# A hybrid decoder layer on eight cores: adaLN weights by blocks of output columns, and the first q and k products block by block

## The chip, the cores and the metric

The kernel runs on all 8 cores of one Trainium2 chip. Each core does 2 of the 16 sequences, 32 chunks of 128 positions, with no traffic between cores. The metric is device time in microseconds (us) of the slowest core, the median of several runs; lower is better.

## What is computed

```python
shift, scale, gate = split(silu(c) @ w_ada + b_ada)           # w_ada (1024, 3072)
h = rmsnorm(x, g_pre) * (1 + scale) + shift                   # per sequence
gu, gv, gg, rq, rk, rv, rg = split(h @ w_in)                  # w_in (1024, 3584), 7 groups of 512
y_gmlp = gu * (tril(w_s) @ LN(gv) + b) * silu(gg)             # in chunks of 128 positions, 4 groups
q, k = rotary(rq), rotary(rk) * 128**-0.5                     # 4 heads of 128
y_ret = GN(((q k^T) * decay) v + q state * decay) * silu(rg)  # state carried from chunk to chunk
y = rmsnorm(concat(y_gmlp, y_ret) @ w_out, g_post)
return x + gate * y
```

x is (16, 2048, 1024) in float32. The chunk products are bfloat16. The score of a sequence's position 0 with itself is computed apart in float32, as the q and k of that one row (four sums, one per head), and put into the masked scores.

## The kernel before, in words

The instructions of each engine are written out by hand in the order in which it runs them, with semaphore waits between engines. TensorE (PE) does the products, ScalarE (ACT) and VectorE (DVE) empty PSUM, GpSimd (POOL) does rotations, powers and residual sums. SyncE (SP) issues the float32 loads and stores. POOL's queue issues the loads that cast float32 to bfloat16 on the way.

The program has a head, in which chunks 0 to 2 (`N0` = 3) are worked on side by side while the weights arrive, and then a steady loop over chunks 3 to 31. Only the head is of interest here. In it:

- **w_ada.** POOL loads eight blocks of 128 contraction rows, columns 0 to 2047 (shift and scale; L286), into four buffers of `stage`. For each block PE does 16 small products (L494) that add to the same 16 groups of two PSUM columns (one per sequence), so shift and scale are complete only after the eighth. DVE then forms shT, gsT and Lq (L1002 to L1013).
- **Chunks 0 to 2.** SP loads x (L201), ACT sums the squares (L692) and scales the rows (L698), PE transposes them into p4 (L409), and ACT (L709) and DVE (L886) write hT = transposed x * gs + sh, half of the chunk each.
- **The first position.** `first_q0k0` (L486) multiplies Lq (position 0 of both sequences, the stationary operand, 128x2) with the float32 rows of rq and rk (moving, 128x512), 16 products. Those rows are eight float32 blocks `wq_stage` loaded by SP (L232). DVE multiplies q with k on two partitions and sums per head (L1022 to L1029). A small transfer takes the second sequence's result to partition 0 (L242).
- **q and k.** DVE casts the eight blocks to bfloat16 (L1017). After all eight PE does q and k of chunk 0, 1 and 2 one after the other (`qk_`, L418), 16 products each. `rot_cos`, `rot_sin` (L934, L938) and POOL's `rot` (L316, L317) rotate each chunk; they share At and Bt, so the chunks follow one another.
- **The other groups.** Once block 4 of wq has landed, POOL issues the five other groups of w_in (L279), then the gate columns of w_ada (L357) and half of w_out (L360). v, gv, rg, gg and u follow on PE with `project` (L418). ACT scales the other half of w_out (`wo`, L770).

Of the kernel before, what the change touches and what calls it, by code (L numbers as in the profile page):

```python
# [18 lines left out]
O_GU, O_GV, O_GG, O_RQ, O_RK, O_RV, O_RG = 0, 512, 1024, 1536, 2048, 2560, 3072  # L19
# [25 lines left out]
def build_program():  # L45
# [3 lines left out]
    wada_d = dt_in("w_ada", [D, 3 * D])  # L49
    win_d = dt_in("w_in", [D, PW])  # L50
# [11 lines left out]
    with es:  # L62
        sb = lambda name, shape, dt=F32: es.enter_context(nc.sbuf_tensor(name, list(shape), dt))
        w_in = sb("w_in_sb", [128, 8, PW], BF16)
# [129 lines left out]
        def _(e):  # L194
# [55 lines left out]
            load(xb[0][:], x_d[0:128, :], "xb0")  # L250
# [25 lines left out]
        def _(e):  # L276
            def wload(dst, src, c0, width, sem):
                for kk in range(2):
                    e.dma_start(out=dst[:, kk * 4:(kk + 1) * 4, c0:c0 + width],  # L279
                                in_=src[kk * 512:(kk + 1) * 512, c0:c0 + width].rearrange("(k p) c -> p k c", p=128)  # L280
                                ).then_inc(d_[sem], 16)

            for k in range(8):
# [60 lines left out]
            for c in range(N0):  # L344
                rs(c)
# [823 lines left out]
```

## Time and profile before

| | before |
|---|---|
| median of 3 runs | 653.68 us (653.49 to 676.96) |
| profiled execution, span of the slowest core (core 4) | 652.1 us |
| spans of the eight cores | 648.7 to 652.1 us |
| PE busy | 577.0 us, 88% |
| DVE, ACT, POOL busy | 383.0, 363.5, 373.6 us |
| PE busy from 0 to 38 us | 4.5 us |

A row of the timeline gives start, duration, engine, line, operation, output <- inputs, shapes and the count of instructions merged in it; in brackets stands how long the engine was idle before it and what released it. LDWEIGHTS (PEld) loads the stationary operand, MATMUL streams the moving one; a float32 product appears as two of each. Traffic in GB/s counts bytes as written, so a casting load reads twice what it counts.

### The profile page before, as it was taken

What the parts mean: (1) busy time and instruction counts of PE and PEld (TensorE: products, weight loads), DVE (VectorE), ACT (ScalarE), POOL (GpSimd) and SP (SyncE); (2) the same over time, 40 slices, a digit from 0 to 9 for tenths busy, and PEclk for the clock granted to TensorE, in tenths of its full rate; (3) what the DMA queues carried; (4) which work ended last, traced back from release to release, by engine and by line L of the source; (5) the groups of instructions that cost most, each with busy time, mean ns of one, the idle gap of its engine ahead of it and who ended that gap; (6) DMA issues with size and microseconds to landing.
All of it is one profiled execution on the core that took longest, in us unless ns stands there. A gap on an engine that the chain in (4) does not pass through costs nothing.

```text
span 652.1 us, 12612 instructions; the slowest of 8 cores (648.7 to 652.1 us)
## 1 busy us (share of the span) xinstructions
PE 577.0 (88%) x3207; PEld 279.2 (43%) x3266; DVE 383.0 (59%) x1134; ACT 363.5 (56%) x830; POOL 373.6 (57%) x502
## 2 busy tenths in 40 slices
PE   0169777798979999999999999999999999999983
PEld 0123334453434444444444444444444444444531
DVE  1036543674647766686558555855585558556545
ACT  2134047553653766666666666676667666765332
POOL 1126263542674666666666666666676666666641
PEclk9999889988999999999999999999999999999978
DMA  8999999523444655566555555455555554443224
GB/s 135 192 309 219 197 191 180 172 82 81 104 125 97 146 146 135 134 137 146 146 146 130 140 128 157 130 146 137 144 138 146 147 146 114 113 115 95 81 84 161
DMA packets 112013, 92.53 MB, mean 142 GB/s; under 512 B 89800, under 2 KB 95304, under 8 KB 111944
## 3 DMA queue, kind: packets, MB, share of 16 engines
q1 hardware_dynamic: 103928, 79.15, 46.2%
q0 software_dynamic: 8016, 12.58, 13.1%
q8 instruction: 28, 0.46, 0.3%
q14 instruction: 41, 0.34, 0.2%
HBM read 65.76 MB, written 16.78 MB: 127 GB/s over the span
## 4 chain that ended last, share of the span: by engine, by line
PE 69%; DVE 8%; POOL 7%; DMA 7%; issue 6%; ACT 2%; DVEq 0%; POOLq 0%; ACTq 0%; SPq 0%
PE pr L418 19%; PE pq L418 14%; PE pq L479 14%; PE p L418 13%; DMA stage<-w_ada 5%; PE pq L486 2%; DVE tmpz L987 2%; DMA qkT<-qk 1%; POOL qk L317 1%; POOL qk L316 1%; PE p L465 1%; POOL lnr L300 1%; DVE y L923 1%; PE pr L436 1%; PE pr L479 1%
## 5 line engine op out<-in xcount | busy, mean ns | idle before, releaser
L418 PE MATMUL pr<-w_in_sb,hT 128*128 128x512 bf16 x739 | 173.3, 382 | 1.4 <-issue 0.4
L418 PE MATMUL p<-w_in_sb,hT 128*128 128x512 bf16 x503 | 123.2, 389 | 0.9
L418 PE MATMUL pq<-w_in_sb,hT 128*128 128x512 bf16 x500 | 115.5, 382 | 3.8 <-DVE tmpz L987 2.3
L418 PEld LDWEIGHTS pr<-w_in_sb,hT 128*128 128x128 bf16 x760 | 74.0, 98 | 90.7 <-issue 5.6
L479 PE MATMUL pq<-w_out_sb,yT 128*128 128x512 bf16 x473 | 108.1, 379 | 2.2 <-DVE tmpz L987 1.8
L297 POOL TENSOR_TENSOR lnr<-lnmv,eps 128x4 f32<-128x4 f32 x32 | 6.4, 201 | 136.0 <-DVE lnmv L896 136.0
L730 ACT ACTIVATE vh<-pr,lnb,lnr 128x128 f32<-128x128 f32 x120 | 45.1, 456 | 67.1 <-POOL lnb L302 67.1
L709 ACT ACTIVATE hT<-hT,shT,gsT 128x128 bf16<-128x128 bf16 x200 | 79.6, 492 | 0.0
L978 DVE TENSOR_SCALAR zra<-zss 128x1 f32<-128x1 f32 x32 | 6.8, 213 | 120.1 <-ACT junk L764 120.1
L418 PEld LDWEIGHTS pq<-w_in_sb,hT 128*128 128x128 bf16 x512 | 48.2, 98 | 59.1 <-issue 5.1
L764 ACT ACTIVATE junk<-pq 128x512 bf16<-128x512 f32 x60 | 35.8, 597 | 66.9 <-PE pq L479 66.8
L479 PEld LDWEIGHTS pq<-w_out_sb,yT 128*128 128x128 bf16 x480 | 46.8, 98 | 58.7 <-issue 2.3
L418 PEld LDWEIGHTS p<-w_in_sb,hT 128*128 128x128 bf16 x520 | 49.1, 100 | 49.6 <-issue 4.3
L342 POOL TENSOR_TENSOR xb<-xb,tmpz 128x1024 f32<-128x1024 f32 x28 | 66.0, 2356 | 2.8 <-DVE tmpz L987 2.8
L739 ACT ACTIVATE onb<-p,gnb,gnr 128x128 bf16<-128x128 f32 x128 | 48.1, 457 | 21.2 <-POOL gnb L326 20.0
L333 POOL TENSOR_TENSOR y<-onb,srg 128x512 bf16<-128x512 bf16 x32 | 37.2, 1164 | 34.2 <-ACT onb L739 31.9
L698 ACT ACTIVATE xsb<-xf,rstd 128x1024 bf16<-128x1024 f32 x32 | 36.8, 1153 | 14.5 <-POOL rstd L292 14.5
L308 POOL TENSOR_TENSOR vln<-vh,lngB 128x512 bf16<-128x512 f32 x32 | 40.7, 1272 | 6.9 <-ACT vh L730 5.5
L316 POOL TENSOR_TENSOR qk<-At,Bt 128x512 bf16<-128x512 f32 x32 | 40.6, 1269 | 5.5 <-DVE Bt L938 5.5
L692 ACT ACTIVATE junk<-xf 128x1024 bf16<-128x1024 f32 x32 | 33.9, 1058 | 15.1 <-DMA xf<-x 15.1
L317 POOL TENSOR_TENSOR qk<-At,Bt 128x512 bf16<-128x512 f32 x32 | 42.2, 1318 | 0.0
L923 DVE SCALAR_TENSOR_TENSOR y<-p,cpk_sb,ug 128x128 bf16<-128x128 f32 x124 | 34.9, 345 | 7.9 <-DVE ug L916 7.3
(136 smaller groups left out, 815.8 us busy)
## 6 DMA issues: line engine op xcount, KB each, us to landing
xf<-x SPq DMA_DIRECT2D x32, 512.0 KB, 4.6
xb<-x SPq DMA_DIRECT2D x32, 512.0 KB, 3.5
out<-xb SPq DMA_DIRECT2D x32, 512.0 KB, 2.6
w_in_sb<-w_in POOLq DMA_DIRECT2D x10, 512.0 KB, 28.7
stage<-w_ada POOLq DMA_DIRECT2D x8, 512.0 KB, 13.5
stage<-w_ada POOLq DMA_DIRECT2D x2, 1024.0 KB, 52.8
xb<-w_in SPq DMA_DIRECT2D x3, 512.0 KB, 12.1
gp<-w_in SPq DMA_DIRECT2D x2, 512.0 KB, 15.0
```

Source lines behind the costliest of these rows:

```text
L308: e.tensor_tensor(out=vln[c % 2][:], in0=vh[:], in1=lngB[:], op=ALU.mult).then_inc(s_["pool_ln"], 1)
L316: e.tensor_tensor(out=q4[:, :, 0, :], in0=A4[:, :, 0, :], in1=B4[:, :, 0, :], op=ALU.subtract)
L317: e.tensor_tensor(out=q4[:, :, 1, :], in0=A4[:, :, 1, :], in1=B4[:, :, 1, :], op=ALU.add).then_inc(s_["pool_rot"], 1)
L333: e.tensor_tensor(out=y[g % 2][:, 512:1024], in0=onb[:], in1=srg[g % 2][:], op=ALU.mult).then_inc(s_["pool_yr"], 1)
L342: e.tensor_tensor(out=xb[c % 3][:], in0=xb[c % 3][:], in1=tmpz[:], op=ALU.add).then_inc(s_["pool_res"], 1)
L418: ins = e.matmul(ps, lhsT=hT[c % 3][:, k, :], rhs=w_in[:, k, col0:col0 + 512], start=(k == 0), stop=(k == 7))
L479: ins = e.matmul(b_z(c)[:, half * 512:(half + 1) * 512], lhsT=yT[c % 3][:, k * 128:(k + 1) * 128], rhs=w_out[:, k, half * 512:(half + 1) * ...
L698: e.activation(out=xsb[c % 2][:], in_=xf[c % 3][:], func=AF.Copy, scale=rstd[:, c % NX:c % NX + 1]).then_inc(s_["act_xs"], 1)
L709: ins = e.activation(out=hT[c % 3][:, k, :], in_=src, func=AF.Identity, scale=gsT[:, k, b:b + 1], bias=shT[:, k, b:b + 1])
L730: ins = e.activation(out=vh[:, qs], in_=b_gv(c)[:, qs], func=AF.Identity, scale=lnr[c % 2][:, q:q + 1], bias=lnb[c % 2][:, q:q + 1])
L739: ins = e.activation(out=onb[:, hs], in_=p7[:, hs], func=AF.Identity, scale=gnr[g % 2][:, h:h + 1], bias=gnb[g % 2][:, h:h + 1])
L923: ins = e.scalar_tensor_tensor(out=y[c % 2][:, qs], in0=b_mix(c)[:, qs], scalar=bsT[:, q:q + 1], in1=ug[:, qs], op0=ALU.add, op1=ALU.mult)
```

## The change

Six things are changed, all in the head:

1. On the host w_ada is laid out so that a block k holds, for each of the 128 partitions, the weights of output columns 128k to 128k+127 of shift and of scale, for all eight contraction blocks. One block now gives the complete shift and scale of model block k (`ada`, 16 products). DVE turns them into shT and gsT of that block (`shift_scale`).
2. The transposed chunks 0 to 2 are copied unscaled into hT (`raw`) and scaled in place per block (`modulate`, three chunks), which also makes Lq of the block. PE transposes them into p7; ACT's halves of hT for these chunks are gone.
3. q and k of the three chunks are accumulated together, one model block at a time, in three PSUM pairs (`first_qk`: 6 products per block).
4. `first_q0k0` has the operands exchanged: the float32 weights are stationary (128x128, eight products per block), Lq (two columns) moves. The two partitions' work and the small transfer go; one product with ones sums over the partitions.
5. The weights lie in DRAM in longer rows: the groups of w_in in rows of 8 KB per transfer and partition (2 KB before), the gate columns in 16 KB (4 KB before), q and k columns as an array of their own.
6. Issues and small pieces move: SP issues x of chunks 1 and 2 and the eight wq blocks without a wait, x of chunks 3 to 7 later; ACT's square sums and scalings of chunks 3 to 5 come between `gg` of chunks 0 to 2; `wo(0)` and `wo(1)` go into the first pass of the loop.

```diff
@@ SP @@
-            e.wait_ge(s_["pe_ada"], 3)
             front(1)
-            e.wait_ge(s_["pe_ada"], 5)
             front(2)
-            e.wait_ge(s_["pe_ada"], 6)
             for k in range(8):
-                load(wq_stage[k], win_d[k * 128:(k + 1) * 128, O_RQ:O_RQ + 1024], f"wq{k}")
+                load(wq_stage[k], wqk_d[k * 128:(k + 1) * 128, :], f"wq{k}")
...
+            e.wait_ge(d_["w_rg"], 32)
             front(3)
+            e.wait_ge(d_["w_gg"], 32)
             front(4)
+            qk_transpose(2)
+            e.wait_ge(d_["w_gu"], 32)
             front(5)
-            front(6)
-            front(7)
-            e.wait_ge(s_["dve_s4"], 3)
-            load(s4b[:], s4[1:2, :], "s4")
-            e.wait_ge(d_["w_gg"], 32)
             for k in range(4):
-                if k == 2:
-                    qk_transpose(2)
                 if k >= 2:
                     e.wait_ge(s_["act_wo"], k - 1)
                 load(wo_stage[k % 2][:], wout_d[(4 + k) * 128:(5 + k) * 128, :], f"wo{k % 2}")
+                if k == 1:
+                    front(6)
+                    front(7)
@@ POOL @@
+            for k in range(4):
+                wada(k)
...
-            e.wait_ge(d_["wq4"], 16)
...
+            rs(0)
+            wada(4)
+            rs(1)
+            wada(5)
+            rs(2)
+            wada(6)
+            wada(7)
+            e.wait_ge(d_["wq5"], 16)
@@ PE @@
+            def ada(k):
+                e.wait_ge(d_[f"wa{k % 4}"], 16 * (k // 4 + 1))
+                if k > 0:
+                    e.wait_ge(s_["dve_gs"], 2 * k)
+                for t in range(2):
+                    for kk in range(8):
+                        ins = e.matmul(p4[:, t * 16 + 2 * k:t * 16 + 2 * k + 2], lhsT=wa_stage[k % 4][:, kk * 256 + t * 128:kk * 256 + (t + 1) * 128],
+                                       rhs=cTb[:, kk, :], start=(t == 0 and kk == 0), stop=(t == 1 and kk == 7))
+                ins.then_inc(s_["pe_ada"], 1)
+
+            def first_qk(k):
+                e.wait_ge(s_["dve_hm"], k + 1)
+                e.wait_ge(s_["dve_cast"], k + 1)
+                for c in range(N0):
+                    for half in range(2):
+                        ins = e.matmul(b_qk(c)[:, half * 512:(half + 1) * 512], lhsT=hT[c][:, k, :], rhs=w_in[:, O_RQ + half, k, :],
+                                       start=(k == 0), stop=(k == 7))
+                    if k == 7:
+                        ins.then_inc(s_["pe_k"], 1)
+
             def first_q0k0(k):
                 e.wait_ge(d_[f"wq{k}"], 16)
-                for half in range(2):
-                    ins = e.matmul(pq[0:NB, half * 512:(half + 1) * 512], lhsT=Lq[:, k, :], rhs=wq_stage[k][:, half * 512:(half + 1) * 512],
-                                   start=(k == 0), stop=(k == 7))
+                e.wait_ge(s_["dve_lq"], k + 1)
+                for j in range(8):
+                    ins = e.matmul(p7[:, 2 * j:2 * j + 2], lhsT=wq_stage[k][:, j * 128:(j + 1) * 128], rhs=Lq[:, k, :],
+                                   start=(k == 0 and j == 0), stop=(k == 7 and j == 7))
                 ins.then_inc(s_["pe_q0"], 1)
...
+            ada(0)
+            x_transpose(0)
+            x_transpose(1)
+            ada(1)
+            x_transpose(2)
+            e.wait_ge(s_["dve_r0"], 1)
             for k in range(8):
...
+                first_qk(k)
                 first_q0k0(k)
-                if k in (1, 3):
-                    e.wait_ge(s_["dve_hT"], k // 2 + 1)
-                    x_transpose(k // 2 + 1)
-
-            e.wait_ge(s_["dve_cast"], 8)
-            qk_(0)
-            e.wait_ge(s_["dve_q0"], 1)
-            qk_(1)
+                if k + 2 < 8:
+                    ada(k + 2)
...
@@ ACT @@
+            sq(0)
+            sq(1)
+            xs(0)
+            sq(2)
+            xs(1)
+            xs(2)
             table(0)
-            sq(0)
-            xs(0)
-            sq(1)
-            xs(1)
-            sq(2)
-            hT_half(0)
-            xs(2)
-            hT_half(1)
-            hT_half(2)
-            sq(3)
-            sq(4)
-            xs(3)
-            xs(4)
-            sq(5)
...
             s_bf(1)
             rg(2)
+            sq(3)
             gg(0)
+            xs(3)
             gg(1)
+            sq(4)
             gg(2)
-            wo(0)
+            xs(4)
             hT_half(3)
-            wo(1)
             yT_(0)
             yT_(1)
+            sq(5)
@@ DVE @@
+            def raw(c):
+                e.wait_ge(s_["pe_xT"], c + 1)
+                e.tensor_copy(out=hT[c][:].rearrange("p k t -> p (k t)"), in_=p7.bitcast(BF16)).then_inc(s_["dve_raw"], 1)
+
+            def shift_scale(k):
+                e.wait_ge(s_["pe_ada"], k + 1)
+                e.tensor_scalar(out=shT[:, k, :], in0=p4[:, 2 * k:2 * k + 2], scalar1=baT[:, k:k + 1], scalar2=None, op0=ALU.add).then_inc(s_["dve_gs"], 1)
+                e.tensor_scalar(out=gsT[:, k, :], in0=p4[:, 16 + 2 * k:18 + 2 * k], scalar1=baP[:, k:k + 1], scalar2=gpre[:, k:k + 1],
+                                op0=ALU.add, op1=ALU.mult).then_inc(s_["dve_gs"], 1)
+                e.wait_ge(s_["dve_gs"], 2 * k + 2)
+
+            def modulate(k):
+                if k == 0:
+                    e.wait_ge(s_["dve_raw"], N0)
+                for c in range(N0):
+                    ins = e.tensor_scalar(out=hT[c][:, k, :], in0=hT[c][:, k, :], scalar1=gsT[:, k, 0:1], scalar2=shT[:, k, 0:1],
+                                          op0=ALU.mult, op1=ALU.add)
+                ins.then_inc(s_["dve_hm"], 1)
+                e.tensor_tensor(out=Lt[:], in0=x0n[:, k, :], in1=gsT[:, k, :], op=ALU.mult).then_inc(s_["dve_x0"], 1)
+                e.wait_ge(s_["dve_x0"], k + 2)
+                e.tensor_tensor(out=Lq[:, k, :], in0=Lt[:], in1=shT[:, k, :], op=ALU.add).then_inc(s_["dve_lq"], 1)
+
+            def cast(k):
+                e.wait_ge(d_[f"wq{k}"], 16)
+                e.tensor_copy(out=w_in[:, O_RQ:O_RK + 1, k, :], in_=wq_stage[k].rearrange("p (g c) -> p g c", g=2)).then_inc(s_["dve_cast"], 1)
+
             rt(0)
             rt(1)
+            shift_scale(0)
+            raw(0)
             rt(2)
...
-            hT_half(0)
+            raw(1)
+            raw(2)
+            modulate(0)
             for k in range(8):
-                e.wait_ge(d_[f"wq{k}"], 16)
-                e.tensor_copy(out=w_in[:, k, O_RQ:O_RQ + 1024], in_=wq_stage[k]).then_inc(s_["dve_cast"], 1)
-                if k in (2, 4):
-                    hT_half(k // 2)
...
+                if k < 7:
+                    shift_scale(k + 1)
+                    modulate(k + 1)
+                cast(k)
```

How the pieces stand in the two programs is shown at two places. On PE, before: the w_ada products, the transposes and the first-position products end, and q and k of chunk 0 (`pr`, L418) begin. In these rows `stage` are the buffers of w_ada, `At`, `Bt`, `xb`, `tmpz` and `gp` those of the wq blocks.

```order
L494 MATMUL p<-cTb,stage 128x2 x64
L500 MATMUL p<-sqs,ones_f 128x2
L494 MATMUL p<-cTb,stage 128x2 x64
L409 MATMUL p<-identb,xsb 128x128 x8
L486 MATMUL pq<-At,Lq 2x512 x2
L486 MATMUL pq<-Bt,Lq 2x512 x2
...
L418 MATMUL pr<-w_in_sb,hT 128x512 x16
L418 MATMUL pq<-w_in_sb,hT 128x512 x16
```

On PE in the changed kernel, from the last w_ada block ahead of the loop over k to the second pass of it (L495 is `ada`, L504 `first_qk`, L513 `first_q0k0`, L413 a transpose):

```order
L495 MATMUL p<-cTb,stage 128x2 x16
L413 MATMUL p<-identb,xsb 128x128 x8
L504 MATMUL pr<-w_in_sb,hT 128x512 x2
L504 MATMUL pq<-w_in_sb,hT 128x512 x2
L504 MATMUL p<-w_in_sb,hT 128x512 x2
L513 MATMUL p<-Lq,At 128x2 x8
L495 MATMUL p<-cTb,stage 128x2 x16
...
L513 MATMUL p<-Lq,Bt 128x2 x8
```

The six q and k products of a block, its eight first-position products and the w_ada products of the block after next now alternate, eight times.

On DVE, before: the forming of Lq, one half of a chunk's hT, and the casts of the first three wq blocks.

```order
L1013 TENSOR_TENSOR Lq<-sqt,shT 128x16
L886 TENSOR_SCALAR hT<-p,gsT,shT 128x128 x4
L1017 CAST w_in_sb<-At 128x1024
L1017 CAST w_in_sb<-Bt 128x1024
L1017 CAST w_in_sb<-xb 128x1024
```

On DVE in the changed kernel, the pass k = 1 of its loop, from `shift_scale(2)` (L1018, L1019) over `modulate(2)` (L1027 to L1032) to `cast(1)` (L1036), and the start of the next pass:

```order
L1018 TENSOR_SCALAR shT<-p,cpk_sb 128x2
L1019 TENSOR_SCALAR gsT<-p,baP,cpk_sb 128x2
L1027 TENSOR_SCALAR hT<-hT,gsT,shT 128x128 x3
L1030 TENSOR_TENSOR Lt<-x0n,gsT 128x2
L1032 TENSOR_TENSOR Lq<-Lt,shT 128x2
L1036 CAST w_in_sb<-Bt 128x2x512
L1018 TENSOR_SCALAR shT<-p,cpk_sb 128x2
```

The cast of a wq block, which before followed the casts ahead of it, now stands behind the shift, the scale and the scaling of the model block after it.

## Rows read from the trace of the kernel before

**Rows 1.** Chain that ended last, in order of time: start, duration, what (core 4).

```profile
3.38 17.64 DMA stage<-w_ada
22.26 15.53 DMA stage<-w_ada
60.58 1.23 DVE At L934
```

**Rows 2.** Timeline of PE: the float32 product, products of w_ada's sixth and eighth block.

```profile
21.58 0.57 PE L500 MATMUL p<-sqs,ones_f 128*128 128x2 f32 x2
29.50 0.57 PE L494 MATMUL p<-cTb,stage 128*128 128x2 bf16 x16 [4.11 <-DMA stage<-w_ada]
37.92 0.56 PE L494 MATMUL p<-cTb,stage 128*128 128x2 bf16 x16 [3.77 <-DMA stage<-w_ada]
```

**Rows 3.** Stretches: length, busy PE, PEld, DVE, ACT, POOL, granted clock, DMA share, GB/s.

```profile
30.00:38.00 8.00, 0.71 (x22) 0.62 (x20) 0.42 (x3) 3.13 (x5) 1.64 (x3) 1.00 1.01 248
91.20:94.80 3.60, 3.60 (x16) 1.83 (x17) 1.39 (x8) 1.50 (x4) 1.66 (x3) 0.58 1.06 263
131.80:135.00 3.20, 3.20 (x10) 1.27 (x10) 2.03 (x7) 3.04 (x6) 0.00 (x0) 0.50 0.43 82
```

**Rows 4.** Timeline of ACT: x of chunk 0 landed, and a chunk's rows scaled.

```profile
11.98 1.06 ACT L692 ACTIVATE junk<-xf 128x1024 bf16<-128x1024 f32 x1 [3.55 <-DMA xf<-x]
31.88 1.15 ACT L698 ACTIVATE xsb<-xf,rstd 128x1024 bf16<-128x1024 f32 x1 [1.04 <-POOL rstd L292]
```

**Rows 5.** Timeline of DVE: small pieces, scaling, cast, rotation, scaling from SBUF.

```profile
38.60 0.17 DVE L1002 TENSOR_TENSOR shT<-p,cpk_sb 128x16 f32<-128x16 f32 x1 [1.72 <-PE p L494]
38.96 0.18 DVE L1005 SCALAR_TENSOR_TENSOR gsT<-gsA,cpk_sb 128x16 f32<-128x16 f32 x1
42.15 0.68 DVE L1017 CAST w_in_sb<-At 128x1024 bf16<-128x1024 f32 x1
47.51 1.10 DVE L886 TENSOR_SCALAR hT<-p,gsT,shT 128x128 bf16<-128x128 bf16 x4 [3.48 <-ACT hT L709]
71.91 1.21 DVE L938 TENSOR_TENSOR Bt<-pr,sinT 128x1024 f32<-128x1024 f32 x1
78.75 0.63 DVE L1045 TENSOR_SCALAR cmask<-cmask_sb 128x128 f32<-128x128 f32 x4
```

**Rows 6.** Timeline of PE: the first-position products, then products with 512 columns.

```profile
40.30 3.23 PE L486 MATMUL pq<-At,Lq 128*2 128x512 f32 x4 [0.93 <-DVE Lq L1013]
43.37 1.88 PE L486 MATMUL pq<-Bt,Lq 128*2 128x512 f32 x4
57.00 3.40 PE L418 MATMUL pr<-w_in_sb,hT 128*128 128x512 bf16 x15 [0.16 <-issue]
73.37 0.67 PE L429 MATMUL pr<-identb,qk 128*128 128x128 bf16 x8 [2.61 <-DVE Bt L938]
73.97 3.46 PE L418 MATMUL p<-w_in_sb,hT 128*128 128x512 bf16 x8
```

**Rows 7.** Timeline of PEld: stationary operands of 128x128: bfloat16, then float32 twice.

```profile
11.82 0.51 PEld L494 LDWEIGHTS p<-cTb,stage 128*128 128x128 bf16 x16 [11.82 <-issue]
21.55 0.50 PEld L500 LDWEIGHTS p<-sqs,ones_f 128*128 128x128 f32 x2
151.12 0.30 PEld L578 LDWEIGHTS p<-stage,ones_f 128*128 128x128 f32 x2 [3.03 <-issue]
```

**Rows 8.** Timeline of PE: 64 products of two columns, and what follows.

```profile
129.71 1.84 PE L653 MATMUL p<-cTb,stage 128*128 128x2 bf16 x64 [3.42 <-ACT onb L739]
131.80 3.19 PE L418 MATMUL pr<-w_in_sb,hT 128*128 128x512 bf16 x7 [0.24 <-issue]
```

**Rows 9.** Timeline of PE: products after a shorter wait.

```profile
106.10 0.38 PE L465 MATMUL p<-vln,wsTb 128*128 128x128 bf16 x4 [2.48 <-ACT gp L752]
106.33 1.89 PE L418 MATMUL pq<-w_in_sb,hT 128*128 128x512 bf16 x8
```

**Rows 10.** Timeline of ACT: the last piece ahead of the loop that PE waits for.

```profile
108.81 1.50 ACT L709 ACTIVATE hT<-p,shT,gsT 128x128 bf16<-128x128 bf16 x4 [1.45 <-PE p L409]
```

More of the change, by code:

```diff
@@ L18 @@
 PW = 3584
-O_GU, O_GV, O_GG, O_RQ, O_RK, O_RV, O_RG = 0, 512, 1024, 1536, 2048, 2560, 3072
+O_GU, O_GV, O_GG, O_RV, O_RG, O_RQ, O_RK = range(7)
 EPS = 1e-6
@@ L48, in build_program @@
     x_d = dt_in("x", [G * 128, D])
-    wada_d = dt_in("w_ada", [D, 3 * D])
-    win_d = dt_in("w_in", [D, PW])
+    wada_d = dt_in("w_ada", [D, 2 * D])
+    wgate_d = dt_in("w_gate", [128, 8 * D])
+    wqk_d = dt_in("w_qk", [D, D])
+    win_d = dt_in("w_in", [5 * 128, 8 * 512])
     wout_d = dt_in("w_out", [D, D])
@@ L276, in _, with wada, wload @@
         def _(e):
[L277 to L283, printed above, removed]
+            def wada(k):
                 if k >= 4:
                     e.wait_ge(s_["pe_ada"], k - 3)
-                e.dma_start(out=wa_stage[k % 4], in_=wada_d[k * 128:(k + 1) * 128, 0:2048]).then_inc(d_[f"wa{k % 4}"], 16)
+                e.dma_start(out=wa_stage[k % 4], in_=wada_d[k * 128:(k + 1) * 128, :]).then_inc(d_[f"wa{k % 4}"], 16)
+            def wload(group, sem):
+                for kk in range(2):
+                    e.dma_start(out=w_in[:, group, kk * 4:(kk + 1) * 4, :].rearrange("p k c -> p (k c)"),
+                                in_=win_d[group * 128:(group + 1) * 128, kk * 2048:(kk + 1) * 2048]).then_inc(d_[sem], 16)
             def rs(c):
@@ L488, in first_q0k0 @@
                 ins.then_inc(s_["pe_q0"], 1)
+            e.wait_ge(s_["dve_s0"], 1)
+            e.wait_ge(s_["dve_ones"], 1)
+            e.matmul(p5[:, 0:NB], lhsT=ones_f[:], rhs=sqs[:], start=True, stop=True).then_inc(s_["pe_s0"], 1)
             e.wait_ge(s_["act_c"], 1)
-            for k in range(8):
-                e.wait_ge(d_[f"wa{k % 4}"], 16 * (k // 4 + 1))
-                for j in range(16):
-                    ins = e.matmul(p6[:, j * 2:(j + 1) * 2], lhsT=wa_stage[k % 4][:, j * 128:(j + 1) * 128], rhs=cTb[:, k, :],
-                                   start=(k == 0 and j == 0), stop=(k == 7 and j == 15))
-                ins.then_inc(s_["pe_ada"], 1)
-                if k == 3:
-                    e.wait_ge(s_["dve_s0"], 1)
-                    e.wait_ge(s_["dve_ones"], 1)
-                    e.matmul(p5[:, 0:NB], lhsT=ones_f[:], rhs=sqs[:], start=True, stop=True).then_inc(s_["pe_s0"], 1)
@@ L1032, in _ @@
+            e.wait_ge(s_["pe_q0"], 2)
             rot_cos(0)
             rot_sin(0)
-            rt(5)
+            e.wait_ge(s_["pe_q0"], 8)
+            e.tensor_copy(out=U[:], in_=p7[:, 0:8]).then_inc(s_["dve_q0"], 1)
+            e.wait_ge(s_["dve_q0"], 1)
+            e.tensor_tensor(out=qk0[:], in0=p7[:, 8:16], in1=U[:], op=ALU.mult).then_inc(s_["dve_s4"], 1)
             rot_cos(1)
             rot_sin(1)
+            e.wait_ge(s_["pe_s4"], 1)
+            e.tensor_tensor(out=s4[:], in0=p7[:, 16:24].rearrange("p (h b) -> p h b", b=NB),
+                            in1=cpk[:, C_GI:C_GI + 4].unsqueeze(2).to_broadcast([128, 4, NB]), op=ALU.mult).then_inc(s_["dve_s4"], 1)
@@ L1146 @@
     gkv, epsp, gCi, invf, cst = _consts()
+    wa = w_ada[:, :2 * D].reshape(8, 128, 2, 8, 128)
+    groups = w_in.reshape(8, 128, 7, 512)
     shared = dict(
-        w_ada=w_ada, w_in=w_in, w_out=w_out, wsT=f(ws.transpose(2, 0, 1).reshape(128, 512)),
+        w_ada=f(wa.transpose(3, 1, 0, 2, 4)).reshape(D, 2 * D),
+        w_gate=f(w_ada[:, 2 * D:].reshape(8, 128, D).transpose(1, 0, 2)).reshape(128, 8 * D),
+        w_qk=f(w_in[:, 1536:2560]),
+        w_in=f(groups[:, :, [0, 1, 2, 5, 6]].transpose(2, 1, 0, 3)).reshape(5 * 128, 4096), w_out=w_out, wsT=f(ws.transpose(2, 0, 1).reshape(128, 512)),
         lng_r=f(np.broadcast_to(lng.reshape(1, 512), (128, 512))), **cst)
```

130 lines of the change are left out of this document (53 added, 77 removed).

## The prediction

> **What bounds the kernel now.** I read the chain of work that ended last in order of time, then the timeline of the head, then single rows of each kind of instruction. From chunk 3 on the kernel is a loop that the change leaves alone, with PE as the busy engine. So only the time at which the head is through can move the result. The chain starts with 33 us of waiting for the eight w_ada blocks, the last of which is there at 37.9 us [rows 1, 2]. Then come the first-position products from 40.3 us [rows 6] and q and k of chunk 0 from 57.0 us [rows 6], and at 60.6 us DVE starts to rotate chunk 0 [rows 1]. From there the three rotations run one after the other until 71.91 + 1.21 = 73.1 us [rows 5], and the rest of the head hangs on them. "Start of the first rotation", 60.6 us, is therefore the milestone against which I sum. The reader is to see in [rows 6] that the first-position work is PE time on the path: 1.9 us for a block (four pieces) once PE is fast.
>
> **TensorE's clock.** Two speeds are seen. Seven products of 512 columns take 3.19 us with a granted clock of 0.50 in that stretch (1.2 GHz) [rows 3, 8]; one lasts about 0.63 us there, so they start (3.19 - 0.63)/6 = 0.427 us apart. Fifteen take 3.40 us [rows 6], one lasting 0.38, so 0.216 us apart (2.4 GHz). After 2.61 us of idleness PE came back slow: eight products in 3.46 us [rows 6]. After 2.48 us it came back fast: eight in 1.89 us [rows 9]. After 64 products of two columns it was slow too [rows 8], though a 3.42 us wait lay ahead of those.
>
> **The new loop, step by step.** What gates what in the changed program is the heart of this. On DVE `cast(k)` stands behind `shift_scale(k+1)` and `modulate(k+1)`. `shift_scale(k+1)` waits for `ada(k+1)` on PE. `first_qk(k)` waits for `cast(k)`, and `ada(k+2)` stands behind `first_qk(k)` and `first_q0k0(k)` on PE. So neither engine can run ahead: PE ends `ada(k+2)`, idles while DVE does a shift, a scale, three scalings and a cast, then does `first_qk(k+1)`, `first_q0k0(k+1)` and `ada(k+3)`, while DVE idles. It is a closed ring; a step costs the sum of both sides. Its terms:
>
> - `first_qk`: 6 products of 512 columns. Slow 6 x 0.427 = 2.56 us, fast 6 x 0.216 = 1.29 us.
> - `first_q0k0`: 8 float32 products with a 128x128 stationary operand, two instruction pairs each, so 16 pairs. The nearest row is the one such product of before: two pairs in 0.57 us, of which a pair alone is 0.35, so 0.22 us from one to the next [rows 2], and its loads take 0.50 us for two [rows 7]. 16 x 0.22 = 3.5 us slow. The later float32 pair, in fast state, takes 0.30 us [rows 7]; half the spacing, 0.11, gives 1.76 us. What limits is the load of the stationary operand; the two moving columns cost nothing. The bounds are the bfloat16 load, sixteen in 0.51 us [rows 7] or 0.44 us for a step, below, and 16 x 0.35 = 5.6 us, nothing overlapped, above. I take 3.5.
> - `ada`: 16 bfloat16 products of two columns, 0.57 us of which 0.44 count [rows 2].
> - PE's idle time: to DVE 0.1; shift and scale 0.45 (the starts of two dependent small pieces lie 0.36 apart, 38.60 to 38.96 [rows 5]); three scalings of 128x128, bounded by 0.63/4 = 0.16 us each for SBUF input and 1.10/4 = 0.27 us for PSUM input [rows 5]; Lt and Lq 0.3; cast 0.68 [rows 5]; back to PE 0.2. That is 2.2 to 2.55 us, and I take 2.4.
>
> A step is 2.56 + 3.5 + 0.44 + 2.4 = 8.9 us slow, and 1.29 + 1.76 + 0.44 + 2.4 = 5.9 us fast. Six steps have all four terms (k = 0 to 5); step 6 has the first two, and step 7's cast follows step 6's at once.
>
> The Trainium skill, "TensorE: Matmul & The Clock Gate", section "Weight-path perf modes", says that the fast load of stationary operands is not used for float32, and section "LDWEIGHTS (loading the stationary operand)" puts a load of 128 columns at 128/1.2 = 107 ns. By that figure as an estimate `first_q0k0` would cost 16 x 0.107 = 1.7 us a step and the kernel would come out near 672 us. The row of before, 0.22 us, is twice that; a single pair shows it, so the figure is not excluded.
>
> **When the loop starts.** x of chunk 0 lands at 12.0 us [rows 4], as before. In the changed kernel x of chunks 1 and 2 and wq block 0 follow it in SP's queue at once, beside w_ada. How that queue fares beside POOL's casting loads: from 30 to 38 us 248 GB/s were written [rows 3]; two w_ada blocks (2 x 0.524 MB) in 37.92 - 29.50 = 8.42 us [rows 2] are 125 of them, which leaves 123 for SP, 4.3 us for a 0.524 MB load. So x of chunk 2 lands near 20.6 us and wq block 0 near 24.9 us. Behind x of chunk 2 stand its square sum and two scalings on ACT (1.06 + 2 x 1.15 [rows 4]), a transpose, DVE's copy of a 128x1024 tile (1.2, as a rotation of that size [rows 5]), the scalings of blocks 0 and 1 (2 x 1.3) and the cast (0.7). 20.6 + 3.4 + 1.0 + 1.2 + 2.6 + 0.7 = 29.5 us. The last w_ada blocks do not gate: block 6 is issued after `ada(2)` and needed four steps later.
>
> **The sum.** First rotation at 29.5 + 6 x 8.9 + (2.56 + 3.5) + 2 x 0.427 + 0.1 = 89.9 us, against 60.6: +29.3 us. q and k of all three chunks are then complete. That saves little: before, those of chunks 1 and 2 were hidden beside the rotations, and they only took PE time there that had cover; `qk_transpose(0)` moves from behind the rotations (0.67 us [rows 6]) to beside them, -0.7. The 16 products of q and k a chunk are as many as before, the first-position products cost 1.9 us a block before, so nothing is saved in either. ACT's halves of hT and DVE's two-partition work fall away, but the ring replaces them on the path. ACT's new pieces between the `gg`, two square sums and two scalings (4.4 us [rows 4]), less `wo(0)` (1.15) and less the 1.45 us idleness ahead of hT of chunk 3 [rows 10], put that piece 1.8 us later, with the powers on POOL some 2.5 us; PE's `y_transpose(1)` waits for it: +2.5. `wo` in the first pass and the longer rows in DRAM I cost at nothing: the five groups of w_in are issued near 47 us, in step 2, and have until 90 us, more cover than before. If the head were quick that cover would be gone, which the last rival prices. Sum: +31.1 us. On the profiled execution's 652.1 us that is 683.2; the median of the runs, 653.7, lies 1.6 us above its span, so **684.8 us**.
>
> **Rivals.**
>
> - *PE fast in the first-position products only (the ring's steps 2.56 + 1.76 + 0.44 + 2.4 = 7.2 us).* For it: PE has just had 2.6 us of dense products. Against it: the first position's products in before became fast only after some 3 us of dense work [rows 6]. First rotation at 77.8 us, +19.0 us, **673 us**.
> - *PE fast throughout,* if 2.4 us idleness does not make it slow, as 2.48 did not [rows 9]. Against it: 2.61 did [rows 6], and every step has some 2 us of two-column products ahead of its idleness. First rotation at 68.4 us, +9.6 us, **663 us**. The same time comes out if the clock is slow but a float32 load costs no more than a bfloat16 one (step 5.8 us). Both are no change by more than 2%.
> - *Loads and products do not overlap* (0.35 us a pair, step 11.0 us): first rotation at 104.6 us, +45.8 us, **700 us**. A pair of rows shows an overlap, so it is unlikely.
> - *The ring is hidden, and only the transfers bound* (other side). w_ada, x, wq and constants, 14.3 MB read, at 2 x 125 + 123 = 373 GB/s from 3.4 us, are there at 41.8 us; a last scaling, cast and six products put the first rotation at 45 us: -15.6 + 1.8 = -13.8 us, **640 us**. It needs steps of at most 2.5 us, less than DVE's side alone; it decides only if DVE's pieces were far cheaper than their rows and PE fast. At steps of about 4.4 us the kernel would take as long as before.
>
> **How the numbers follow.** I give the slow ring 0.46, the half-fast one 0.22, fast or cheap loads together 0.17, no overlap 0.10, and the faster side 0.05. A measurement of this kernel tells about 2% (13 us) from no change. Slower is 0.46 + 0.22 + 0.10 = 0.78, within 2% 0.17, faster 0.05. The range runs from just below the fast case's 663 to the slow ring with DVE at its upper bound and a start 10 us later, 696. It leaves out the last two rivals, 0.15. The likeliest case's own range is 678 to 693.
>
> **What would show it.** In the changed kernel PE should stand idle 2.2 to 2.6 us ahead of each of six `first_qk`, released by DVE's cast, and DVE 4 to 7 us ahead of each `shift_scale`, released by PE. Steps should be 8.9 us long, q and k complete near 90 us, and the six products of a block 2.8 us long. The first-position loads should stand 0.22 us apart. If they stand 0.11 or 0.03 apart, or PE is fast, the first or second rival holds. If the first `first_qk` comes well before or after 29.5 us, the start was mis-sized. The forecast is wrong in kind if PE's wait ahead of `first_qk` ends with a transfer.

## The result, and the profile after

| | before | after |
|---|---|---|
| median of 4 runs | 654.97 us (653.49 to 676.96) | 691.11 us (690.96 to 693.48) |
| span of the profiled core | 652.1 us | 689.4 us |
| spans of the eight cores | 648.7 to 652.1 us | 685.3 to 689.4 us |
| PE, PEld busy | 577.0, 279.2 us | 605.0, 308.6 us |

The ratio is 1.057, with a 95% interval of 1.053 to 1.061: slower, by some 37 us. In some executions the cores of a die show a lower granted clock and the time is longer (the 676.96 us of before is one; without it the median is 653.68 us), and these are left out of all comparisons below. The page of after, its totals and the granted clock in 40 slices:

```profile
span 689.4 us, 12930 instructions; the slowest of 8 cores (685.3 to 689.4 us)
PE 605.0 (88%) x3364; PEld 308.6 (45%) x3364; DVE 388.9 (56%) x1176; ACT 359.0 (52%) x818; POOL 371.1 (54%) x502
PEclk9999659887899999999999999999999999999999
```

PE's share is 88% as before, although the kernel is 5.7% longer: PE is busy for 28 us more. The share hides both the waits and the reason for the extra busy time. The timeline of the head shows them. One step of the ring on PE (L504 `first_qk`, L513 `first_q0k0`, L495 `ada`) and the start of the next:

```profile
33.36 1.01 PE L504 MATMUL pr<-w_in_sb,hT 128*128 128x512 bf16 x2 [4.66 <-DVE w_in_sb L1036]
35.88 3.41 PE L513 MATMUL p<-Lq,At 128*128 128x2 f32 x16
39.15 0.56 PE L495 MATMUL p<-cTb,stage 128*128 128x2 bf16 x16
42.22 1.01 PE L504 MATMUL pr<-w_in_sb,hT 128*128 128x512 bf16 x2 [2.50 <-DVE w_in_sb L1036]
71.29 2.24 PE L513 MATMUL p<-Lq,xb 128*128 128x2 f32 x16
```

The same step on DVE, and the first rotation, which answers to the third line of [rows 1]:

```profile
39.82 0.22 DVE L1018 TENSOR_SCALAR shT<-p,cpk_sb 128x2 f32<-128x2 f32 x1 [6.61 <-PE p L495]
40.34 0.76 DVE L1027 TENSOR_SCALAR hT<-hT,gsT,shT 128x128 bf16<-128x128 bf16 x3
41.38 0.69 DVE L1036 CAST w_in_sb<-Bt 128x1024 bf16<-128x1024 f32 x1
92.26 1.23 DVE L949 TENSOR_TENSOR At<-pr,cosT 128x1024 f32<-128x1024 f32 x1 [6.32 <-PE pr L504]
```

This is the ring. PE ends `ada` at 39.7 us, DVE works from 39.8 to 42.1, PE resumes at 42.2, and a step lasts 8.86 us. Rows of the same form stand at 33.36, 42.22, 51.07, 59.92 and 68.78 us. One step, with the fast `first_q0k0` of 2.24 us, lasts 7.65. The waits view of the first 105 us sums the two sides; its columns are the total, the number of waits and the longest, in us:

```profile
DVE shT L1018 <- PE p L495: 38.4, 6, 6.6
PE pr L504 <- DVE w_in_sb L1036: 19.7, 7, 4.7
```

Both engines wait for each other inside one loop: DVE for 38.4 us, PE for 19.7, of which 4.7 stand ahead of the first step and six times 2.50 between the steps. That is what tells a ring from a bound engine.

**Where the 37.3 us of span came from.** I compare the same milestones. First rotation: 60.58 [rows 1] to 92.26, +31.7. The scores (q times k) of chunks 1, 2 and 3 (L436), and the issue of the transpose of chunk 3's q and k, in before:

```profile
83.11 0.39 PE L436 MATMUL pr<-qkT 128*128 128x128 bf16 x4
114.20 0.39 PE L436 MATMUL pr<-qkT 128*128 128x128 bf16 x4
125.99 1.24 SPq L212 DMA_TRANSPOSE qkT<-qk  x1
134.78 0.60 PE L436 MATMUL pr<-qkT 128*128 128x128 bf16 x4
```

and in after, with the mixing product (w_s times LN(gv), L471) and SP's queue between:

```profile
112.80 0.39 PE L442 MATMUL pr<-qkT 128*128 128x128 bf16 x4
138.27 0.58 PE L471 MATMUL p<-vln,wsTb 128*128 128x128 bf16 x4 [5.43 <-ACT gp L768]
138.65 3.62 PE L424 MATMUL pq<-w_in_sb,hT 128*128 128x512 bf16 x8
148.56 0.39 PE L442 MATMUL pr<-qkT 128*128 128x128 bf16 x4
158.82 0.33 SPq L198 DMA_DIRECT2D wo_stage<-w_out  x1
163.64 2.52 SPq L214 DMA_TRANSPOSE qkT<-qk  x1
```

Scores of chunk 1: +29.7, so 2.0 us were won since the first rotation. Mixing: 106.10 [rows 9] to 138.27, +32.2. From the scores of chunk 1 to it lie 22.99 us before and 25.47 in after: ACT's new pieces stand between the `gg`, and PE waits 5.43 us for ACT, 2.48 before. Scores of chunk 2: +34.4, a further 2.2 us. No wait of PE accounts for these: behind the 5.43 us PE came back slow and took 3.62 us for the eight products that took 1.89 before [rows 9], and 0.4 us more for the transposes behind them. Scores of chunk 3, at 173.76 in after: +39.0, another 4.6 us. The chain of after, in order of time, says why:

```profile
159.34 1.15 ACT w_out_sb L786
163.64 9.98 DMA qkT<-qk
173.76 0.59 PE pr L442 x4
```

SP waits at its third and fourth load of w_out until ACT has read the two buffers. ACT now does that in the loop's first pass, from 157.6 and 159.3 us on. The transpose of chunk 3's q and k stands behind those loads in SP's queue. It goes out at 163.64, which is 37.7 us later than before, and takes 9.98 us to land; PE waits 4.41 us for it. Later the loop regains 1.7 us.

### The profile page after: what moved, and what is told of

Its sections match the earlier page's. It is cut to its first block, busy times and chain, and to the rows that moved or that the text cites. A ratio compares the mean times of both kernels' runs of the same rounds, so it can differ in the third digit from the quotient of the medians.

```text
span 689.4 us, 12930 instructions; the slowest of 8 cores (685.3 to 689.4 us)
## 1 busy us (share of the span) xinstructions
PE 605.0 (88%) x3364; PEld 308.6 (45%) x3364; DVE 388.9 (56%) x1176; ACT 359.0 (52%) x818; POOL 371.1 (54%) x502
## 4 chain that ended last, share of the span: by engine, by line
PE 74%; DVE 7%; POOL 5%; DMA 5%; issue 5%; ACT 3%; SPq 1%; DVEq 0%; POOLq 0%; ACTq 0%
PE pr L424 19%; PE pq L424 14%; PE pq L485 14%; PE p L424 13%; PE p L513 4%; DMA xf<-x 3%; DMA qkT<-qk 2%; DVE tmpz L999 1%; PE pr L504 1%; PE p L471 1%; PE pq L504 1%; PE p L504 1%; PE pr L442 1%; DVE hT L1027 1%; PE p L462 1%
## 5 line engine op out<-in xcount | busy, mean ns | idle before, releaser
L424 PE MATMUL p<-w_in_sb,hT 128*128 128x512 bf16 x504 | 121.2, 384 | 0.8 <-DVE Bt L953 0.8
L424 PE MATMUL pq<-w_in_sb,hT 128*128 128x512 bf16 x504 | 117.6, 387 | 1.7 <-DVE tmpz L999 1.5
L424 PEld LDWEIGHTS pr<-w_in_sb,hT 128*128 128x128 bf16 x736 | 72.3, 99 | 87.9 <-issue 6.2
L424 PEld LDWEIGHTS p<-w_in_sb,hT 128*128 128x128 bf16 x504 | 47.4, 99 | 47.4 <-issue 3.4
L331 POOL TENSOR_TENSOR y<-onb,srg 128x512 bf16<-128x512 bf16 x32 | 37.2, 1163 | 33.8 <-ACT onb L755 31.5
L732 ACT ACTIVATE qkT<-pr 128x1024 bf16<-128x1024 bf16 x3 | 3.1, 1023 | 76.5 <-PE pr L435 76.5
L315 POOL TENSOR_TENSOR qk<-At,Bt 128x512 bf16<-128x512 f32 x32 | 42.2, 1319 | 0.0
```

The source lines that it names most:

```text
L315: e.tensor_tensor(out=q4[:, :, 1, :], in0=A4[:, :, 1, :], in1=B4[:, :, 1, :], op=ALU.add).then_inc(s_["pool_rot"], 1)
L331: e.tensor_tensor(out=y[g % 2][:, 512:1024], in0=onb[:], in1=srg[g % 2][:], op=ALU.mult).then_inc(s_["pool_yr"], 1)
L424: ins = e.matmul(ps, lhsT=hT[c % 3][:, k, :], rhs=w_in[:, group, k, :], start=(k == 0), stop=(k == 7))
```

## The experiments

All start from the changed kernel, except for the one of long rows. Steps are the distances between two `first_qk`.

**Breaking the ring on DVE.** The cast no longer waits for `ada(k+1)`:

```diff
             for k in range(8):
+                cast(k)
                 if k < 7:
                     shift_scale(k + 1)
                     modulate(k + 1)
-                cast(k)
```

> The changed kernel with one line moved: in DVE's loop over blocks the cast of block k comes ahead of the shift, scale and scaling of block k+1. Ring theory (PE and DVE gate each other in a closed ring): PE no longer waits ahead of first_qk, the six waits of 2.50 us go, about 15 us, so 676 us if PE stays slow (steps of 6.4 us, 8.9 before). If the now unbroken stretch also makes PE fast, a step is 3.5 us and the time near 655. Rival (the transfers of w_ada and wq bound the loop, the ring only shows where the wait falls): within 2 us of 691, the waits ahead of first_qk then end with a transfer.

Measured: 663.34 us, ratio to before 1.0137 [1.0100, 1.0174]. PE's timeline, core 5:

```profile
50.80 1.01 PE L504 MATMUL pr<-w_in_sb,hT 128*128 128x512 bf16 x2
53.32 2.01 PE L513 MATMUL p<-Lq,xb 128*128 128x2 f32 x16
55.59 0.59 PE L504 MATMUL pr<-w_in_sb,hT 128*128 128x512 bf16 x2
56.88 1.84 PE L513 MATMUL p<-Lq,xb 128*128 128x2 f32 x16
```

No row has a wait in brackets, so the place of the cast in DVE's order is enough to close the ring or to open it. The first steps last 6.21 us, which is PE's own pieces alone (2.51 + 3.27 + 0.43 from start to start). Then PE becomes fast and stays so; a step is 3.39 us. The time lies between the two expectations because both happened, one after the other: each of the eight cores turned fast within its first four steps. One line of order is worth 28 us, of which six waits of 2.50 us are 15 and the faster clock most of the rest.

**Breaking it on PE instead.**

```diff
-                first_q0k0(k)
                 if k + 2 < 8:
                     ada(k + 2)
+                first_q0k0(k)
```

> The changed kernel with PE's order alone altered: the w_ada products of block k+2 come ahead of the first-position products of block k, DVE as in the changed kernel. Ring theory: DVE's 2.5 us are then worked off beside the first-position products (3.4 us slow), so the same 15 us go, 676 us, with the same steps of 6.4 us. If it is the cast's place and not the ring that costs, nothing changes here (691). The rival that transfers bound: 691 too.

Measured: 677.58 us, 1.0351 [1.0327, 1.0375]. Timeline of PE:

```profile
62.83 1.93 PE L513 MATMUL p<-Lq,xb 128*128 128x2 f32 x16
65.47 0.59 PE L504 MATMUL pr<-w_in_sb,hT 128*128 128x512 bf16 x2 [0.71 <-DVE w_in_sb L1036]
67.93 3.55 PE L513 MATMUL p<-Lq,tmpz 128*128 128x2 f32 x16
```

Ahead of slow steps the waits are gone here too, steps are 6.40 us, and the forecast is met. But on this core PE has a single fast step (1.93) and falls back. Behind it DVE's side (2.5 us) is no longer covered and shows as a wait of 0.71 us. Either order opens the ring, and one of them also becomes and stays fast: the ring's price is the waits, 8.86 - 6.4 = 2.5 us a step, and above them a clock that depends on the order.

**The float32 products made cheap.** The same products with the bfloat16 weights already in `w_in` as stationary operand, and Lq in bfloat16 (its declaration, not shown, changes too):

```diff
-lhsT=wq_stage[k][:, j * 128:(j + 1) * 128], rhs=Lq[:, k, :]
+lhsT=w_in[:, O_RQ + j // 4, k, (j % 4) * 128:(j % 4 + 1) * 128], rhs=Lq[:, k, :]
```

> The changed kernel with the first-position products in bfloat16: the stationary operand is the cast copy of the weights, Lq is bfloat16 too; the ring stays. This computes the first position's own score less exactly. Load theory (a 128x128 float32 stationary operand costs two loads 0.21 us apart): sixteen become eight of 0.027 us, 3.4 us a step become 0.2, so steps of 5.6 us instead of 8.9 and 8 x 3.2 = 26 us less, 665 us. Rival (the products' latency or PE's issue bounds, not the kind of load): at most half of it, steps above 7 us.

Measured: 672.97 us, 1.0268 [1.0233, 1.0302].

```profile
41.03 1.01 PE L504 MATMUL pr<-w_in_sb,hT 128*128 128x512 bf16 x2 [2.51 <-DVE w_in_sb L1036]
43.54 0.40 PE L513 MATMUL p<-Lq,w_in_sb 128*128 128x2 bf16 x8
46.86 1.01 PE L504 MATMUL pr<-w_in_sb,hT 128*128 128x512 bf16 x2 [2.50 <-DVE w_in_sb L1036]
```

Eight products take 0.40 us instead of 3.41, and the wait stays 2.50: the step is a sum, and one term of it fell, to 5.84 us. The first rotation, at 73.1 us, is 19.2 us earlier, not the 26 I had expected. A step gave 3.0 us, and one of after's steps was already shorter. The ring starts 1.8 us later on this core (7) than on core 6 of after; that is mostly the spread of the cores, 33.3 to 34.8 us in after and 33.8 to 35.2 here.

**The start of the ring.** POOL forms the third chunk's powers (`rs(2)`) ahead of `wada(5)`:

```diff
             rs(1)
-            wada(5)
             rs(2)
+            wada(5)
```

> The changed kernel with POOL's order altered at one place: the power for chunk 2 (rs(2)) ahead of the sixth w_ada issue, which waits for PE. Theory for the late start of the loop (33.4 us, 29.5 forecast): POOL stands in that wait until 25.0 us while x of chunk 2 has been there since 20.6, so the start comes 3 to 4 us earlier, near 30, and the time is 687 to 688. Rival (x of chunk 2 or wq block 0 arrive late): the start stays at 33.4 and the time at 691.

Measured: 689.6 us, 1.0545 [1.0513, 1.0577]. Timeline of after, where `wada(5)` (L279) waits for PE to free its buffer, with `rs(2)` (L290) and ACT's scaling behind:

```profile
24.98 0.58 POOL L279 DMA_DIRECT2D stage<-w_ada  x1 [6.89 <-PE p L495]
25.58 0.57 POOL L290 TENSOR_TENSOR rstd<-rtmp,neghalf 128x1 f32<-128x1 f32 x1
26.29 1.15 ACT L716 ACTIVATE xsb<-xf,rstd 128x1024 bf16<-128x1024 f32 x1 [3.53 <-POOL rstd L290]
```

and of the experiment:

```profile
31.40 1.01 PE L504 MATMUL pr<-w_in_sb,hT 128*128 128x512 bf16 x2 [4.67 <-DVE w_in_sb L1036]
```

The ring starts 2.0 us earlier (2.6 in the mean of the eight cores), and the median falls by 1.5 us. The direction is as expected, the size is not: I had expected 3 to 4 us of both. ACT's square sum of chunk 2 begins, behind the landing of its x, at 20.58 us in after and 21.33 here; from there to the first `first_qk` it is 12.8 and 10.1 us.

**Long rows in DRAM alone,** put into the kernel before (`w_in` by groups of 512 columns, rows of 8 KB; the gate columns in 16 KB; the q and k columns and those of shift and scale as arrays of their own; all else as it was).

> The kernel before with the long DRAM rows alone: the five groups of w_in in rows of 8 KB, the gate columns in 16 KB, q and k columns as their own array; nothing moved. Theory (those loads had cover, nobody waited for them): within 1 us of the kernel before, though the groups may land earlier. Rival (the loads are part of what bounds the head): 2 to 6 us faster.

Measured: 657.4, 659.3 and 659.7 us beside 655.1 to 655.9, ratio 1.0052 [1.0020, 1.0084]. Section 6 of the page (KB of one, median us from issue to landing), of before:

```profile
w_in_sb<-w_in POOLq DMA_DIRECT2D x10, 512.0 KB, 28.7
```

and with long rows:

```profile
w_in_sb<-w_in POOLq DMA_DIRECT2D x10, 512.0 KB, 26.3
```

The landings are 2.4 us shorter, and no time was gained by it. The 0.5% more is within 2%; I have no cause for it.

**`wo(0)` and `wo(1)` back behind `gg`,** out of the loop's first pass:

```diff
             xs(4)
+            wo(0)
             hT_half(3)
+            wo(1)
...
-                if s == N0:
-                    wo(0)
                 rg(s)
-                if s == N0:
-                    wo(1)
```

> The changed kernel with ACT's scalings wo(0) and wo(1) back ahead of and behind hT of chunk 3, as before. Theory: in the changed kernel SP stands at the third w_out load until wo(0) is done at 158.8 us and issues the transpose of chunk 3's q and k behind four loads at 163.6; it lands 10 us later, and PE's scores wait. With wo(0), wo(1) early, SP is free before 150 us, the transpose is issued at once, and about 4.5 us go: 686.5 us. Rival (the late transpose is hidden by what follows, since the loop catches up): within 1 us of 691.

Measured: 685.7 to 687.4 us, 1.0471 [1.0443, 1.0500]. Timeline of SP and PE, on core 1:

```profile
146.26 0.39 PE L442 MATMUL pr<-qkT 128*128 128x128 bf16 x4
158.05 1.22 SPq L214 DMA_TRANSPOSE qkT<-qk  x1
166.70 0.39 PE L442 MATMUL pr<-qkT 128*128 128x128 bf16 x4
```

From the scores of chunk 2 to those of chunk 3 it is 20.4 us again (20.6 before, 25.2 in after). PE no longer waits for the transpose. This is the term that the prediction had at nothing.

**ACT's square sums and scalings out from between `gg`,** tried twice: `sq(3)`, `sq(4)`, `xs(3)`, `xs(4)` ahead of `qkT_(0)`, with their pieces on DVE and POOL ahead of the rotations. The second has the edit of `wo` too.

> The changed kernel with the square sums and scalings of chunks 3 and 4 back ahead of ACT's first qkT, where ACT is idle for 76 us, and their small pieces on DVE and POOL with them. Theory (they delay gg of chunks 1 and 2, and with them the mixing product of chunk 0, by 2.7 us): 688.4 us. Rival (those us are caught up before the steady loop): within 1 us of 691.

> The changed kernel with both later moves undone: wo(0), wo(1) early and the square sums and scalings of chunks 3 and 4 ahead of ACT's first qkT. Theory: about 4.6 and 2.7 us, so 691 - 7 = 684 us, and what is left over 655 (29 us) is the ring and its late start. Rival (the two overlap, since both delay ACT at the same place): 686 to 687 us.

Measured: 691.6 to 697.6 us, 1.0588 [1.0473, 1.0704], and 689.88 us, 1.0531 [1.0492, 1.0571]. PE in the first, core 7, from the scores of chunk 1 over the mixing product to the scores of chunk 2, and DVE ahead of the first rotation:

```profile
112.67 0.39 PE L442 MATMUL pr<-qkT 128*128 128x128 bf16 x4
135.66 0.38 PE L471 MATMUL p<-vln,wsTb 128*128 128x128 bf16 x4 [1.33 <-ACT gp L768]
135.89 1.89 PE L424 MATMUL pq<-w_in_sb,hT 128*128 128x512 bf16 x8
143.66 0.39 PE L442 MATMUL pr<-qkT 128*128 128x128 bf16 x4
92.06 0.15 DVE L893 TENSOR_SCALAR rtmp<-ssq 128x1 f32<-128x1 f32 x1 [6.95 <-ACT junk L710]
```

Neither median is the one expected, because the edit was no clean removal: it put the square sum of an x that comes late ahead of the first rotation, and DVE waited for it (6.95 us here, 11.16 on core 5 of the second run), which cost what the rest gained. But the distances within a trace show what ACT's pieces did. From the scores of chunk 1 to the mixing product it is 22.99 us again (25.47 in after), and from there to the scores of chunk 2 it is 8.00 us (10.29 in after, 8.10 before), with the eight products at 1.89 us. On all eight cores of the second run PE waits 1.2 to 2.4 us ahead of the mixing product, and the eight products behind it take 1.89 us; on those of after it waits 4.0 to 6.5 us, and they take 3.30 to 3.62. So ACT's pieces cost 2.5 us as a wait and 2.2 as a slower clock behind it. On core 7, where the first rotation came 1.0 us later than in after, the scores of chunk 3 came 4.7 us earlier, at 166.84 for 171.53 us.

**Combinations.** The cast first, `rs(2)` and `wo` early, and the first-position products of blocks 2 to 7 deferred behind the loop (`ada` ahead of those of blocks 0 and 1, and DVE's rotations ahead of the work on the first score, came with it):

> Four edits of the changed kernel together: the cast ahead of the next block's shift and scale; the first-position products of blocks 2 to 7 behind the loop, beside the rotations; rs(2) ahead of the sixth w_ada issue; wo(0) and wo(1) early. Ring theory: eight steps of 6 dense and 16 small products, 3.0 us slow and about 2.4 us (DVE's side) fast, from 30 us, so the first rotation near 51 us and 650 less 9 to 10 us for it: 643 us, faster than both kernels. Rival (transfers now bound: wq blocks land until 38 us, w_ada's last after a wait for PE): the steps are held up by transfers, the first rotation comes near 58 us and the time is 651 us, or the groups of w_in come too late for PE and it is no faster than the kernel before.

Measured: 661.79 and 663.85 us, 1.0112 [1.0039, 1.0185]. Chain, then the next piece of PE:

```profile
54.77 20.27 PE p L513 x96
75.28 3.19 PE pr L424 x7
```

The rotation begins at 53.2 us, but v of chunk 0 stands behind 96 float32 pairs that run slowly, 0.21 us apart, for 20 us. (That is the slowest core. On the seven others the first 48 took 5.4 to 7.6 us, most of them fast, and on all eight the last 32 were slow, 6.97 us.) Work deferred on the engine that bounds still stands ahead of what comes next.

Then bfloat16 products in place of the deferral, and, in a second kernel, x of chunks 3 and 4 loaded early with their ACT pieces early too:

> The changed kernel with: the cast ahead of the next block's shift and scale; the first-position products in bfloat16, in their place in the loop (the first position's own score is less exact); rs(2) ahead of the sixth w_ada issue; wo(0) and wo(1) early. In the run with deferred products the last wq blocks landed at 46.9 and 50.9 us and the first rotation began at 53.2 us; then 96 slow float32 products held PE for 20 us. Theory (ring gone, transfers bound the loop, the deferred products were what cost): first rotation near 54 us, 7 us earlier than before, less 2.7 us for ACT's square sums between the gg: 649 us, faster than the 655 of before by about 1%. Rival (the groups of w_in land too late for v and gv now): PE waits for a transfer from 57 us on, and the time is 655 or more.

> The run before it with x of chunks 3 and 4 loaded right behind the constants, and their square sums and scalings ahead of ACT's first qkT, as before the change. Theory: the mixing product of chunk 0 comes 2.7 us earlier, 646 to 647 us. Rival (1 MB more ahead of the groups of w_in delays those by 3 us, and PE waits for them): no better than the run before it.

Measured: 656.13 us, a single run, for the first; 661.46 and 662.85 us for the second; no ratio for either. ACT's timeline of the first, on core 2:

```profile
109.84 1.15 ACT L786 ACTIVATE w_out_sb<-wo_stage,cpk_sb 128x1024 bf16<-128x1024 f32 x1 [4.83 <-DMA wo_stage<-w_out]
```

Once the head is quick, `wo` early is wrong: ACT waits for a load of w_out that has not come. In the second kernel the rotation hung on x of chunk 4 and began near 73 us.

The last one takes the cast first, bfloat16 products and `rs(2)`, leaves `wo` in the loop, and moves SP's third and fourth w_out loads behind the transpose of chunk 3 (only the added lines are shown):

```diff
                 if s < G - 1:
                     qk_transpose(s)
+                if s == N0:
+                    for k in (2, 3):
+                        e.wait_ge(s_["act_wo"], k - 1)
+                        load(wo_stage[k % 2][:], wout_d[(4 + k) * 128:(5 + k) * 128, :], f"wo{k % 2}")
```

> The changed kernel with: the cast ahead of the next block's shift and scale; the first-position products in bfloat16 in their place (the first position's own score is less exact); rs(2) ahead of the sixth w_ada issue; wo(0), wo(1) left in the loop's first pass; and SP's third and fourth w_out loads behind the transpose of chunk 3's q and k. In the run with wo(0) early, ACT waited 4.8 us for its w_out rows (they landed at 109.8 us) and the time was 656 us. Theory (a quick head has to keep wo late, because the transfers lag, and the late wo costs 4.6 us only by holding SP ahead of the transpose): both go, 650 us, about 1% faster than the kernel before. Rival (another transfer takes over, such as the gate columns or w_out's other half, or x of chunk 3): PE or ACT waits for it and the time stays at 654 to 656.

Measured: **648.54 us** (647.6 to 649.5), 0.9907 [0.9892, 0.9922]: 42.6 us below after, and 0.9% below before, which is less than 2% but clear of 1. Timeline, core 2:

```profile
44.24 0.54 PE L496 MATMUL p<-cTb,stage 128*128 128x2 bf16 x16 [2.44 <-DMA stage<-w_ada]
49.45 0.54 PE L496 MATMUL p<-cTb,stage 128*128 128x2 bf16 x16 [3.18 <-DMA stage<-w_ada]
54.34 1.23 DVE L950 TENSOR_TENSOR At<-pr,cosT 128x1024 f32<-128x1024 f32 x1 [1.33 <-PE pr L505]
```

The rotation begins 6.2 us earlier than before, and the longest waits of PE in the loop are now for w_ada. From the scores of chunk 2 to those of chunk 3 it is 20.2 us, although `wo` stays late: the load in front of the transpose was what made it cost. The first kernel of the pair above, which differs in the place of `wo` and of these loads alone, took 656.13 us. This is close to the rival in which only the transfers bound, later than its 45 us. It rounds the first position's q and k to bfloat16 inputs, so it computes that one score less exactly.

## Why the prediction was right, and which terms were off

- **The ring.** Right, in kind and size: forecast step 8.9 us, measured 8.86; DVE's side 2.4, measured 2.50; the waits end where it said. The cast-first run removes all six between the steps.
- **The float32 loads.** Forecast 0.22 us from one to the next. Sixteen took 3.41 us, 0.21 apart; the bfloat16 run takes 3.0 us a step away. The figure in the Trainium skill, "TensorE: Matmul & The Clock Gate", section "LDWEIGHTS (loading the stationary operand)", 128/1.2 = 107 ns, would as an estimate give 1.7 us for sixteen; the slow steps measure twice that, and the fast ones, sixteen in 1.84 us, agree with it. The Trainium skill, same page, section "Weight-path perf modes", says that float32 gets no fast load, which fits the 0.40 us for eight in bfloat16.
- **The start of the ring.** Mis-sized: 29.5 forecast, 33.36 measured. The landing of x of chunk 2 was right (20.6). Behind it the sum counted ACT, a transpose and DVE at 8.9 us, and left out POOL's queue, where `rs(2)` stood behind `wada(5)`'s wait of 6.89 us. Measured are 12.8 us in after and 10.1 in the `rs(2)` run: POOL's queue is 2.7 of the 3.9 us, and the pieces themselves were 1.2 us too small.
- **The clock.** Mostly slow, as in the likeliest case, but with single fast steps, 7.65 for 8.9 us. With the late start the first rotation came at 92.26 for 89.9 us.
- **From the first rotation to the scores of chunk 1.** Forecast -0.7, measured -2.0. What the other 1.3 us are was not looked into.
- **ACT's pieces.** Forecast +2.5, with PE waiting at `y_transpose(1)`. The size is right, +2.5, but the wait stands ahead of the mixing product. That PE would come back slow behind this wait, +2.2, was in no term, although [rows 6] show it behind a wait of 2.61 us; the two runs with these pieces moved show both going away.
- **`wo` at nothing.** This step failed. I asked who waits for w_out's product, which has cover, and not who stands behind it: ACT's reading frees the buffer for which SP's queue waits, with a transpose behind. 4.6 us in the trace, about 5 us in the run that undoes it (691.11 to 685.8 us).
- **Long rows at nothing.** Held within 2%.
- **Sum.** +31.1 forecast, +37.3 in the spans. The first rotation was 2.4 us later than forecast (the start 3.9, less 1.5 from faster steps); to the scores of chunk 1 it was 1.3 less; PE's slow return cost 2.2 and w_out 4.6; and the loop regained 1.7: 31.1 + 2.4 - 1.3 + 2.2 + 4.6 - 1.7 = 37.3. The ring, the term that decides, is right by its mechanism. That the total is as near as 6 us is in part luck: 10.7 us of terms were too low, and 4.5 us of others went the other way.

## What to carry to other kernels

Where two in-order engines feed each other in one loop, write out for each operation what stands ahead of it in its queue, not just what it needs. If an operation that needs nothing from the other engine (here a cast) stands behind one that does, the loop can cost the sum of both sides. A pipeline of depth two in one operand (`ada(k+2)`) does not help if another queue closes the ring. And when a consumer is moved later, look for the load that reuses its buffer, and for what is queued behind that load. When an engine is made to wait longer, look at what it costs to come back slow, not at the wait alone.

## What was not expected of the hardware

- Two orders of the same products ended in different clock behaviour, with 14 us between the two kernels. With `ada` behind `first_q0k0` (the cast-first run) all eight cores became fast, in the first to the fourth step, and stayed fast. With `ada` ahead, six cores had single fast steps and fell back, and three had both of the last two steps fast. In that order a wait of 0.5 to 0.9 us for DVE follows most fast steps. Such a wait alone does not explain it: in the last kernel core 2 stayed fast behind waits of 0.78, 0.35 and 0.34 us. Why is open.
- The granted clock of a stretch did not show the slow start. Stretches of after on core 7 (columns as in [rows 3], the granted clock third from the end):

```profile
33.30:42.00 8.70, 6.35 (x38) 4.80 (x38) 1.89 (x9) 0.00 (x0) 0.57 (x1) 1.00 1.00 325
60.00:65.00 5.00, 5.00 (x30) 4.11 (x27) 0.00 (x0) 0.00 (x0) 0.00 (x0) 0.50 1.03 160
```

Both hold `first_q0k0` at 3.41 us for 16. The first says 1.00, the second, after that core's first fast step, 0.50. The products of 512 columns stand 0.427 us apart in both, as in the stretch of [rows 3, 8] with 0.50, which is 1.2 GHz. So in the head of this program the spacing of the products is the thing to read.
